# Second stage of twenty expert groups as seven block products, with four accumulators and the activations in PSUM

**Profile.** One profiled execution on the slowest core, in us unless ns is written; L12 is line 12 of the kernel. 1 busy time (PEld: TensorE's weight loads), 2 busy tenths in 40 slices (PEclk: granted clock), 3 DMA queues, 4 the chain that ended last, 5 costly groups with the idle time before them and its releaser, 6 DMA issues.

```text
span 2476.2 us, 29178 instructions
## 1 busy us (share of the span) xinstructions
PE 2373.8 (96%) x11589; PEld 1184.4 (48%) x11797; DVE 1319.7 (53%) x2379; ACT 804.6 (32%) x880; POOL 854.2 (34%) x248
## 2 busy tenths in 40 slices
PE   7999999999999989999899999999999999999998
PEld 3456544444444554544565444444444444444443
DVE  2656555464425534899996555555555552222223
ACT  3232343322333433111587322222222233232321
POOL 0000345556633347420000233333333353424231
PEclk9988999999999999999999999999999999999999
DMA  6020249887852248734488966666666666666531
GB/s 209 23 80 1 102 136 237 245 253 237 250 154 69 69 129 236 214 115 152 175 319 315 318 180 179 185 187 187 187 187 187 187 196 173 192 161 194 124 79 42
DMA packets 401649, 424.98 MB, mean 172 GB/s; under 512 B 275578, under 2 KB 342270, under 8 KB 388740
## 3 DMA queue, kind: packets, MB, share of 16 engines
q1 hardware_dynamic: 395204, 411.93, 55.0%
q10 hardware_dynamic: 6336, 11.54, 1.3%
HBM read 283.97 MB, written 72.35 MB: 144 GB/s over the span
## 4 chain that ended last, share of the span: by engine, by line
PE 69%; DVE 19%; ACT 5%; POOL 2%; issue 2%; DMA 2%; DVEq 0%; SPq 0%; POOLq 0%; ACTq 0%; PEldq 0%
PE ps L1550 42%; PE ps L1817 10%; DVE arena L2492 5%; DVE arena L2499 4%; PE ps L1856 2%; DMA gate_matrix<-split 2%; PE ps L1328 2%; ACT split L1249 2%; PE ps L1643 1%; PE ps L1641 1%; ACT arena L1235 1%; PE ps L1326 1%; PE ps L1833 1%; PE ps L1301 1%; PE ps L1834 1%
## 5 line engine op out<-in xcount | busy, mean ns | idle before, releaser
L1550 PE MATMUL ps<-split,arena 128*128 128x512 bf16 x4232 | 936.7, 380 | 21.0 <-DVE x_sb L2514 9.0
L1550 PEld LDWEIGHTS ps<-split,arena 128*128 128x128 bf16 x4320 | 420.9, 98 | 533.0 <-DVE x_sb L2514 14.4
L868 POOL TENSOR_TENSOR split<-ring,split 128x4096 bf16<-128x4096 f32 x32 | 259.3, 8102 | 891.3 <-ACT split L1249 891.3
L1817 PE MATMUL ps<-arena 128*128 128x512 bf16 x1881 | 415.5, 380 | 2.0
L2514 DVE TENSOR_TENSOR x_sb<-ps,x_sb 128x512 f32<-128x512 f32 x256 | 173.8, 690 | 323.1 <-PE ps L1550 323.1
L2492 DVE TENSOR_TENSOR arena<-arena 128x512 f32<-128x512 f32 x128 | 179.6, 1403 | 238.7 <-ACT arena L1242 142.1
L1550 PE MATMUL ps<-arena,split 128*128 128x512 bf16 x1314 | 292.3, 380 | 7.2 <-PE ps L1550 4.2
L1817 PEld LDWEIGHTS ps<-arena 128*128 128x128 bf16 x1920 | 187.7, 98 | 226.7
L772 POOL TENSOR_TENSOR split<-ring,split 128x4096 bf16<-128x4096 f32 x26 | 207.2, 7970 | 220.5 <-ACT split L1039 218.1
L1550 PEld LDWEIGHTS ps<-arena,split 128*128 128x128 bf16 x1344 | 142.6, 107 | 151.5 <-issue 7.7
L2499 DVE TENSOR_TENSOR arena<-arena 128x512 bf16<-128x512 f32 x128 | 157.3, 1229 | 67.3 <-ACT arena L1235 33.7
(11 more groups left out here) (305 smaller groups left out, 2406.2 us busy)
## 6 DMA issues: line engine op xcount, KB each, us to landing
ring<-in_peer_v SPq DMA_DIRECT2D x32, 2048.0 KB, 7.8
ring<-in_peer_u SPq DMA_DIRECT2D x20, 2048.0 KB, 8.4
ring<-in_w_ff SPq DMA_DIRECT2D x16, 2048.0 KB, 8.5
gate_matrix<-split SPq DMA_DIRECT2D x16, 2048.0 KB, 8.3
arena<-gate_matrix SPq DMA_DIRECT2D x32, 1024.0 KB, 8.4
arena<-in_peer_u SPq DMA_DIRECT2D x48, 512.0 KB, 4.8
turned_table<-u_split SPq DMA_DIRECT2D x48, 512.0 KB, 5.5
ring<-turned_table SPq DMA_DIRECT2D x12, 2048.0 KB, 9.3
```

The costliest lines, as they stand in the source:

```text
L868: pool.tensor_tensor(split[:, s2, 1, :], ring[:, slot, :], split[:, s2, 0, :], ALU.subtract).then_inc(w_lo, 1)
L1550: mm = pe.matmul(dst, a(k), b(k), start=n == 0, stop=n == len(terms) - 1)
L1817: mm = pe.matmul(up_bank(j), a, b, start=n == 0, stop=n == len(terms) - 1)
```

**Old kernel.**

| what | value |
|---|---|
| median of three runs | 2469.15 us (2468.36 to 2478.78) |
| the profiled execution: its time, its span | 2478.06 us, 2476.2 us |
| PE busy | 2373.8 us (96%), 11589 matmuls |
| VectorE (DVE) busy | 1319.7 us (53%) |
| ScalarE (ACT) busy | 804.6 us (32%) |
| GpSimd (POOL) busy | 854.2 us (34%) |
| chain that ended last | PE 69%, DVE 19%, ACT 5%, POOL 2%, DMA 2% |
| line 1550 (`three_pass`) in that chain | 42% |
| granted TensorE clock, mean | 0.987 |

**Task.**

```python
# one block of the second half of the network; xb: normalised tokens (512 in all) x 1024,
# u, v: 16384 experts x 1024, PEER_HEADS = 8, K = 16, N_KEYS = 128
q = (xb @ wq).reshape(t, PEER_HEADS, 2, PEER_DQ // 2)
s = jnp.einsum('thpd,hpkd->thpk', q, subkeys).astype(jnp.float32)
s_top, i_top = lax.top_k(s, K)
cand = (s_top[:, :, 0, :, None] + s_top[:, :, 1, None, :]).reshape(t, PEER_HEADS, K * K)
c_top, c_idx = lax.top_k(cand, K)
e = i1 * N_KEYS + i2                      # the 16 chosen experts of each head
g = jax.nn.softmax(c_top, axis=-1)
act = jax.nn.gelu(jnp.einsum('thkd,td->thk', ue, xb), approximate=False)   # ue = u[e]
out = jnp.einsum('thk,thkd->td', g * act, ve)                              # ve = v[e]
```

**Patch.** Twenty of the 32 groups (every live one but the last) do their second stage by a two by two blocking in the Winograd form of Strassen's scheme: tokens, experts and output columns are each cut in two, and seven products of blocks (256 tokens x 256 experts x 512 columns) of sums of blocks take the place of eight. A product is two outputs of six matmuls. Three of the seven go to parts of `x_sb` and four (`sums_1`, `sums_5`, `sums_6`, `sums_7`) are kept in accumulators over all twenty groups; they are added up once at the end (`products_out`, sixteen additions of 128x512). GpSimd forms four sums of blocks of `v` in place and seven low parts, ScalarE seven high parts. The sums of activation blocks are formed in PSUM, in the banks of the first stage: gelu and gate product are done in place there, and PE may write a pair of these banks again only when both low parts of the pair are made (`part_lo_done`). The eleven stored groups keep eight outputs, and so does the last group. The orders of loads and of work on ScalarE and GpSimd change with it. The diff, cut to its core:

```diff
-        gelu = part(arena, 10240, 2, T)
-        act_g = part(arena, 11264, 2, T)
-        ex_hi = part(arena, 12288, 2, 4, T, dt=BF16)
-        ex_lo = part(arena, 14336, 2, 4, T, dt=BF16)
+        whole_hi = part(arena, 10240, 4, T, dt=BF16)
+        whole_lo = part(arena, 11264, 4, T, dt=BF16)
+        part_hi = [part(arena, at, 7, 2, T // 2, dt=BF16) for at in (8192, 12288)]
+        part_lo = [part(arena, at + 1792, 7, 2, T // 2, dt=BF16) for at in (8192, 12288)]
+        even_copy = [part(arena, 11776, 2, T // 2), part(arena, 8192, 2, T // 2)]
+        last_hi = part(arena, 12288, 4, T, dt=BF16)
+        last_lo = part(arena, 13312, 4, T, dt=BF16)
+
+
+        sums_1 = [consts[:, 0:512], consts[:, 512:1024]]
+        sums_5 = [consts[:, 1024:1536], consts[:, 1536:2048]]
+        sums_6 = [bcast[:, 0:512], bcast[:, 512:1024]]
+        sums_7 = [small[:, 112:624], arena[:, 15872:16384]]
+        split_flat = split[:, :, :, :].rearrange("p s h n -> p (s h n)")
...
-            def v_low(s, slot, s2):
-
-                pool.wait_ge(w_hi, s + (S_EX + 1))
-                pool.tensor_tensor(split[:, s2, 1, :], ring[:, slot, :], split[:, s2, 0, :], ALU.subtract).then_inc(w_lo, 1)
...
+            def block_low(l, n, i, block):
+
+                pool.wait_ge(v_hi, 7 * l + (n + 1))
+                pool.tensor_tensor(part_place(i, 1), block, part_place(i, 0), ALU.subtract).then_inc(v_lo, 1)
+
+            def first_blocks(l, slot):
+
+                b11, b12, b21, b22 = (v_block(slot, e, c) for e in range(2) for c in range(2))
+                block_low(l, 0, 0, b11)
+                pool.wait_ge(v_lo, 7 * l + 1)
+                pool.tensor_tensor(b11, b12, b11, ALU.subtract).then_inc(v_sums, 1)
+                block_low(l, 1, 2, b21)
+                pool.wait_ge(v_sums, 4 * l + 1)
+                pool.tensor_tensor(b12, b22, b12, ALU.subtract).then_inc(v_sums, 1)
+                block_low(l, 2, 1, b11)
+                pool.wait_ge(v_sums, 4 * l + 2)
+                block_low(l, 3, 3, b12)
+
+            def last_blocks(l, slot):
+
+                b11, b12, b21, b22 = (v_block(slot, e, c) for e in range(2) for c in range(2))
+                pool.wait_ge(v_hi, 7 * l + 3)
+                pool.wait_ge(v_lo, 7 * l + 3)
+                pool.tensor_tensor(b11, b22, b11, ALU.subtract).then_inc(v_sums, 1)
+                block_low(l, 4, 4, b22)
+                pool.wait_ge(v_sums, 4 * l + 3)
+                pool.tensor_tensor(b21, b11, b21, ALU.subtract).then_inc(v_sums, 1)
+                block_low(l, 5, 5, b11)
+                pool.wait_ge(v_sums, 4 * l + 4)
+                block_low(l, 6, 6, b21)
...
             with pool.Fori(0, 4) as i:
-                u_low(2 * i + 23, 3)
-                v_low(2 * i + 22, 0, 1)
                 u_low(2 * i + 24, 2)
-                v_low(2 * i + 23, 1, 0)
-            u_low(31, 3)
-            v_low(30, 0, 1)
-            v_low(31, 1, 0)
+                last_blocks(2 * i + 11, 0)
+                first_blocks(2 * i + 12, 1)
+                u_low(2 * i + 25, 3)
+                last_blocks(2 * i + 12, 1)
+                first_blocks(2 * i + 13, 0)
...
+            def first_blocks(l, slot, rounds, past, between=None):
+
+                b11, b12, b21, b22 = (v_block(slot, e, c) for e in range(2) for c in range(2))
+                act.wait_ge(ring_in[slot], arrived(slot, rounds))
+                if past is not None:
+                    product_summed(act, past, 0)
+                block_high(0, b11)
+                if between is not None:
+                    between()
+                if past is not None:
+                    product_summed(act, past, 2)
+                block_high(2, b21)
+                act.wait_ge(v_sums, 4 * l + 1)
+                block_high(1, b11)
+                if past is not None:
+                    product_summed(act, past, 3)
+                act.wait_ge(v_sums, 4 * l + 2)
+                block_high(3, b12)
+
+            def fifth_sixth(l, slot, past):
+
+                b11, b12, b21, b22 = (v_block(slot, e, c) for e in range(2) for c in range(2))
+                if past is None:
+                    act.wait_ge(ex_b, outputs(2 * l) + 5)
+                else:
+                    product_summed(act, past, 5)
+                block_high(4, b22)
+                act.wait_ge(v_sums, 4 * l + 3)
+                block_high(5, b11)
+
+            def seventh(l, slot, past):
+
+                if past is None:
+                    down_summed(act, 2 * l)
+                else:
+                    down_summed(act, past)
+                act.wait_ge(v_sums, 4 * l + 4)
+                block_high(6, v_block(slot, 1, 0))
...
+            def live_gelu(g, j):
+                act.wait_ge(ex_a, 4 * g + (j + 1))
+                act.activation(up_bank(j), up_bank(j), ACT.Gelu).then_inc(ex_gelu, 1)
+
+            def part_high(s, l, buf, p, copy):
+
+                act.wait_ge(ex_mul, 4 * s + (2 * p + 2))
+                four = pair_banks(p)
+                act.activation(part_hi[buf][:, 0:2, p, :], four[:, :, 0, :], ACT.Copy)
+                act.activation(part_hi[buf][:, 2, p, :], four[:, 1, 1, :], ACT.Copy)
+                act.activation(even_copy[copy], four[:, 0, :, :], ACT.Copy).then_inc(part_hi_done, 1)
+
+            def part_sums_high(l, buf, p):
+
+                act.wait_ge(part_step, 8 * l + (4 * p + 4))
+                act.activation(part_hi[buf][:, 3:7, p, :].rearrange("p (b h) t -> p b h t", b=2), pair_banks(p), ACT.Copy).then_inc(part_hi_done, 1)
...
+            def live_step(g, l, buf, slot, rounds, block_six, u_next):
+
+                if u_next is not None:
+                    u_high(*u_next)
+                live_gelu(g, 0)
+                if block_six:
+                    fifth_sixth(l - 1, 1 - slot, g - 2)
+                live_gelu(g, 1)
+                if block_six:
+                    seventh(l - 1, 1 - slot, g - 2)
+                down_summed(act, g - 2)
+                part_high(g, l, buf, 0, 0)
+                part_sums_high(l, buf, 0)
+                live_gelu(g, 2)
+                live_gelu(g, 3)
+                part_high(g, l, buf, 1, 0)
+                first_blocks(l, slot, rounds, g - 1, lambda: part_sums_high(l, buf, 1))
...
-                if not isinstance(g, int) or 4 * g + j >= 4:
-                    pe.wait_ge(ex_gelu, 4 * g + (j - 3))
+                if isinstance(g, int) and g <= EARLY:
+                    if 4 * g + j >= 4:
+                        pe.wait_ge(ex_gelu, 4 * g + (j - 3))
+                else:
+                    pe.wait_ge(part_lo_done, 2 * (g - EARLY) + (j // 2 - 1))
...
-            def expert_down(s, par, s2):
-
-                pe.wait_ge(w_hi, s + (S_EX + 1))
-                pe.wait_ge(w_lo, s + (S_EX + 1))
-                pe.wait_ge(ex_lo_done, 4 * s + 4)
-                wh, wl = high(s2, 4), low(s2, 4)
-                for b in range(8):
-                    t, c = divmod(b, 2)
...
-                    pe.wait_ge(ex_add, 8 * s + (b + 1))
-                    three_pass(down_bank(b), lambda j: ex_hi[:, par, j, rows_], lambda j: ex_lo[:, par, j, rows_],
+                    down_bank_free(s, n)
+                    three_pass(down_bank(outputs(s) + n), lambda j: last_hi[:, j, rows_], lambda j: last_lo[:, j, rows_],
                                lambda j: wh[:, j, cols], lambda j: wl[:, j, cols], 4).then_inc(ex_b, 1)
...
+            def seven_down(s, l, buf, first_bank):
+
+                pe.wait_ge(part_lo_done, 2 * l + 2)
+                for i, q in enumerate((0, 6, 1, 4, 5, 3, 2)):
+                    pe.wait_ge(v_lo, 7 * l + (1, 3, 3, 4, 5, 6, 7)[i])
+                    for r in range(2):
+                        rows_ = slice(r * P, (r + 1) * P)
+                        down_bank_free(s, 2 * i + r)
+                        three_pass(down_bank(first_bank + 2 * i + r), lambda j: part_hi[buf][:, q, j, rows_], lambda j: part_lo[buf][:, q, j, rows_],
+                                   lambda j: part_place(i, 0)[:, j, :], lambda j: part_place(i, 1)[:, j, :], 2).then_inc(ex_b, 1)
...
             def gate_times(activations, par, j):
-                dve.tensor_tensor(act_g[:, j % 2, :].rearrange("p (b t) -> p b t", t=TB), activations.rearrange("p (b t) -> p b t", t=TB),
-                                  gates[:, par, :, j, :], ALU.mult).then_inc(ex_mul, 1)
...
+                tiled = activations.rearrange("p (b t) -> p b t", t=TB)
+                dve.tensor_tensor(tiled, tiled, gates[:, par, :, j, :], ALU.mult).then_inc(ex_mul, 1)
...
+            def add_part(s, n, first_bank):
+                i, r = divmod(n, 2)
+                dve.wait_ge(ex_b, outputs(s) + (n + 2))
+                dst = (sums_1[r], sums_5[r], x_sb[:, r, 0:512], sums_7[r], x_sb[:, r, 512:1024], sums_6[r], x_sb[:, 2 + r, 0:512])[i]
+                src = down_bank(first_bank + n)
+                if isinstance(s, int) and s == 1 and i in (0, 1, 3, 5):
```

(155 more changed lines are left out.)

190 lines of the change are left out of this document (114 added, 76 removed).

**After the run.** Slower: a run takes 4.1% more time than it did.

The changed kernel took 2577.97 us (median of 4 runs, 2570.84 to 2584.75) against 2469.31 us before. The ratio is 1.0411, with a 95% interval of 1.0386 to 1.0437: it is 4.1% slower.

What follows compares the result with a forecast made beforehand. The prediction took PE as the bound where the change acts, with slack on all other engines. Its terms summed as 2469 - 23 - 2 + 2, about 2446 us, with a range of 2420 to 2474 us.

Steps and rivals of the forecast that it cites:

- PE sets the pace, and seven products save 2.6 us per group: Twenty changed groups: PE is the bound, other engines have slack; 12 fewer matmuls each save 2.6 us, 52 us in all.
- In the rounds of two groups there are about 60 us for all this: Rounds of two groups: the added GpSimd, ScalarE and VectorE work has about 60 us; ten groups gain 23 us.
- GpSimd's and VectorE's prices: GpSimd's eleven block operations cost about 2 us each, 22 us; VectorE's SBUF operations take 1.69 us in the earlier rounds.
- The late groups: Ten late groups: late block sums delay VectorE's additions; PE stalls 2 to 3 us per group, the whole gain.
- The prediction's sum: Whole kernel: 2469 - 23 - 2 + 2, about 2446 us.
- The ends: Ends of the kernel: another 1 or 2 us are lost there.
- The way to the other side: Chain doesn't close within 41 us, late groups grow 4 us, earlier rounds gain 1 us per group: about 2500 us; slower 0.11.

**Why the prediction was wrong.**

**The main cause.** The kernel became 4.1% slower because in the rounds of two groups the load of the stored activations was issued behind four transposes in one queue, which themselves came late behind GpSimd's new block work. This closed a loop of 72.7 us: the load lands, VectorE and ScalarE work on it between the additions of PE's outputs, GpSimd makes blocks and low parts, the transposes hold the queue for 15.7 us, and the next load goes out. A round took 73.13 us against 63.13 before, 90 of the 107 us that the span grew. With that one load issued ahead of the transposes, and nothing else changed, the kernel took 2485.46 us, 0.3% more than the kernel before; the load of the `v` rows behind the same transposes was then the next limit. With it also moved the kernel took 2452.34 us, about 1% faster than the kernel before, with a round of 59.57 us.

**PE sets the pace, and seven products save 2.6 us per group.** The prediction took twelve matmuls out of each group. This was right as a count. With the two loads moved a round took 59.57 us instead of 63.13, PE at full clock without a gap. Of these 3.6 us the matmuls are 2.6; the other 1.0 is a stop for an output bank that PE made in each round before (9.0 us in eleven waits) and that the prediction did not count. That PE sets the pace was wrong for the changed kernel as it stands, where PE was busy for 173 of 200 us in these rounds.

**The step that failed: "In the rounds of two groups there are about 60 us for all this, and I expect most of the gain for ten groups there, 23 us."** The prediction added up the work of each engine, compared it with the time there was, and it did fit. It left out when the loads can be issued. The diff gave the load of the stored activations a wait for the live group's second low part, because the buffer was now worked on in place and shared, and put it last in the round's queue. Before, it went out 46.9 us ahead of its first use. After, VectorE waited for it in each round, in one of them for 13.60 us, and PE then for VectorE's additions, 10.59 us. After that stop PE ran seven matmuls at a granted clock of 0.50, which cost some 1.5 us more. This stretch of nine rounds gave +90.0 us instead of a gain.

**The place of the load and GpSimd's new work together.** The kernel before, with the load of the stored activations put last in its queue as well, kept its round at 63.12 us (2485.06 us in all, from one stall of 11.8 us in the first round). With three of the four quarters of a low part of `u` left out of GpSimd's work (6.3 us of a round), the changed kernel came down to 2531.65 us (one run) and a round of 69.4 us. So the late place of the load alone was not enough, and GpSimd's work was part of the loop. An output is six matmuls now instead of twelve, and the products are made in place; what these two add was not tested by itself.

**GpSimd's and VectorE's prices.** About 2 us per block operation was right: 2.13 us for a low part, 2.35 us for most sums. The forecast that VectorE would be tight in these rounds, from products of 1.69 us, was wrong. Already before, 54 of 72 products there took 0.68 us; the mean came from one product of a live group in each round, 8.4 us long beside a GpSimd operation. After, products of live groups lie in PSUM and those of stored groups took 0.68 us. VectorE was busy for 92 of 200 us in these rounds.

**The late groups.** The prediction was that stalls for an output bank take 2 to 3 us per group, the whole gain. A steady late group took 40.26 us instead of 41.44, with one stop that costs 1.4 us. The mechanism, the second pair of banks late and VectorE behind with its additions, is what the trace shows, and its size was taken about twice too large. The stretch of ten gained only 5.4 us, because its first three groups together lost 3.0. The prediction's sum also took off 2 us without saying from what, and no other part of it gives this term.

**The ends.** The prediction gave 1 or 2 us to the ends. The first round alone took 20.7 us more. There the stored group's work starts only when the last stored activation has been written (VectorE waits 32.5 us for it), and the live group's chain follows it: PE waits 12.9 us for the first addition, then 7.0 us for the late load. The 12.9 us stay when both loads are moved, which is a part of why that kernel gains about 1% and not the 2.1% (52 us) that the matmuls alone would give. The stretch from the start of the last group's first stage to the end was 2.5 us shorter, as much as the seven products of the group before it save, so the sixteen final additions cost nothing there.

**The way to the other side.** For a slower kernel, about 2500 us, the prediction named a chain of ScalarE, GpSimd and VectorE that doesn't close within the late groups. The loop that did the harm lay in the earlier rounds and went through a DMA queue.

The transposes cannot be given to any engine's queue: the Trainium skill says that the plain DMA transpose is issued by the Sync or the Scalar engine only ("DMA: Bandwidth & Descriptors", section "DMA Transpose (X-bar)"). All 80 transposes of `u` for the live groups are issued by SP here; no run tried another queue.

**What to carry to other kernels.**

When a change gives a buffer a second user or makes work in place, look for the load that fills it: read how long before its first use it is issued now, and what it will wait for, and what stands ahead of it in its queue. Sum the work of the engines, and then also follow one round of waits from a load back to the same load, queue time included, and compare that with the time of the busiest engine. The place behind slow transposes in a queue is a bad one for a load that another engine needs at the head of its program; here two loads moved by a few lines were worth 5% of the kernel.

**What the runs showed of the hardware.**

In the rounds of two groups, four transposes of `u` in a row held SP's queue for 14.9 to 16.7 us in the kernels before and after. They held it for 17.7 to 19.0 us in the run with less work for GpSimd, where the loads of `v` and `u` went out within 2.5 us ahead of them, and for 20.3 us (9.37 and 10.97) where the load of `v` stood between them. A plain load of 2 MB (`u` or `v`) often held it for 0.33 us. Not always: in the kernel before with the load of the stored activations put last, that load of 1 MB, issued right behind four transposes and two other loads, held the queue for 6.6 to 8.3 us. The Trainium skill says that the time to initiate a DMA is usually small beside the DMA itself ("DMA: Bandwidth & Descriptors", section "Issuing engines are not separate DMA queues"); for the plain loads the traces mostly agree, for these transposes they don't, and the measurement decides.

VectorE's operation of 128x512 with both inputs in SBUF takes 0.68 us when GpSimd is idle. In the kernel before, two of them that met 4096-wide operations of GpSimd took 7.60 and 8.43 us. In the changed kernel, where GpSimd works in pieces of 1024, one that met such a piece took 2.45 us. Timeline of VectorE, first before, then after:

```profile
1496.18 7.60 DVE L2499 TENSOR_TENSOR arena<-arena 128x512 bf16<-128x512 f32 x1 [0.77 <-ACT arena L1235]
1503.70 8.43 DVE L2492 TENSOR_TENSOR arena<-arena 128x512 f32<-128x512 f32 x1
```
```profile
1592.12 2.45 DVE L2717 TENSOR_TENSOR arena<-arena 128x512 bf16<-128x512 f32 x1
```

The mean of 1.69 us that VectorE's gate products had in these rounds before is thus a mix: of 72 in nine rounds, 54 took 0.68 us, nine about 1.0 and nine 8.4. The Trainium skill says that a VectorE instruction with two SBUF inputs contends with a GpSimd instruction that reads SBUF, and that such contention is an exclusive lock ("SBUF — State Buffer", section "Who interferes with whom"). The traces agree: the operation of 8.43 us began 0.5 us after one of GpSimd of 8.39 us and ended 0.5 us after it.
